# Second chunk's conv and gate weights copied to device memory as bf16, read back by the last chunk

## What was changed

While the second chunk (number 1) runs, each of its `wcv` and `wg1` tiles is also written from the ring to a new bf16 array in device memory, when the load three places behind it is issued. A load that overwrites a copied tile waits for that write as well. The last chunk reads these 16 arrays in place of the float32 ones. Sizes: 8 tiles of 128 x 3072 and 8 of 128 x 2048, 10.5 MB in bf16. All these DMAs are issued by GpSimd's queue.

```diff
--- before.py
+++ after.py
@@ -274,7 +274,18 @@
 
 LANDED = [16 * sum(len(pieces_of(i)) for i in range(k % NW, k + 1, NW)) for k in range(len(LOADS))]
 
-SEMS = (["d_w%d" % i for i in range(NW)] + ["d_x%d" % i for i in range(6)] + ["d_y%d" % i for i in range(6)] +
+
+def kept_as(key):
+
+    return (key[0],) + key[2:] if key[0] in ("wcv", "wg1") else None
+
+
+
+COPIED = [k for k, key in enumerate(LOADS) if kept_as(key) and key[1] == LAST - 1]
+COPY_LANDED = {k: 16 * sum(len(pieces_of(i)) for i in COPIED if i % NW == k % NW and i <= k) for k in COPIED}
+COPY_AFTER = 3
+
+SEMS = (["d_w%d" % i for i in range(NW)] + ["d_b%d" % i for i in range(NW)] + ["d_x%d" % i for i in range(6)] + ["d_y%d" % i for i in range(6)] +
         ["d_t%d" % i for i in range(2)] + ["d_p%d" % i for i in range(3)] +
         ["d_xl0", "d_xl1", "d_id", "d_c", "d_vecA", "d_vecB", "d_att", "d_stc", "d_stf", "d_Dk", "d_Ds", "d_fg", "d_gb1", "d_gb2",
          "d_pn", "d_okc", "d_ovc", "d_vc", "d_kc", "d_ok", "d_ov", "d_oc", "d_of",
@@ -322,6 +333,9 @@
     wmix_t = din("wmix_t", [2, 128, 4096])
     wup_t = din("wup_t", [NJF, 128, 2048])
     wdn_t = [[din("wdn_t%d%d" % (h, p), [128, (b - a) * 512]) for p, (a, b) in enumerate(DOWN_JF)] for h in range(2)]
+
+    kept = {kept_as(LOADS[k]): nc.dram_tensor("kept_" + "_".join(str(i) for i in kept_as(LOADS[k])), [128, size_of(LOADS[k])], BF16,
+                                              kind="Internal").ap() for k in COPIED}
 
     y_d = dout("y", [TT_ALL, D])
     o_conv = dout("o_conv", [128, 8 * 34])
@@ -1626,6 +1640,14 @@
 
             e.dma_start(out=ident_b[:], in_=ident_d).then_inc(S["d_id"], 16)
             todo = list(range(len(UNITS)))
+            to_copy = list(COPIED)
+
+            def copy_back(k):
+
+                e.wait_ge(S["d_w%d" % (k % NW)], LANDED[k])
+                for a, b in pieces_of(k):
+                    e.dma_start(out=kept[kept_as(LOADS[k])][:, a:b], in_=ring[:, RING_AT[k] + a:RING_AT[k] + b]).then_inc(S["d_b%d" % (k % NW)], 16)
+
             for k, key in enumerate(LOADS):
 
                 while todo and RING_OVER[k] and at("place", "N", todo[0]) <= max(at("place", i) for i in RING_OVER[k]):
@@ -1636,7 +1658,17 @@
 
                 if key[0] == "wup" and key[2] in (2, 4):
                     mod_ready(e, 2, key[1], 3 if key[2] == 2 else ntiles(key[1]) - 1)
-                src = source(key)
+                while to_copy and (to_copy[0] <= k - COPY_AFTER or to_copy[0] in RING_OVER[k]):
+                    copy_back(to_copy.pop(0))
+                for i in RING_OVER[k]:
+                    if i in COPY_LANDED:
+                        e.wait_ge(S["d_b%d" % (i % NW)], COPY_LANDED[i])
+                if kept_as(key) and key[1] == LAST:
+                    first = KOF[(key[0], LAST - 1) + key[2:]]
+                    e.wait_ge(S["d_b%d" % (first % NW)], COPY_LANDED[first])
+                    src = kept[kept_as(key)]
+                else:
+                    src = source(key)
                 for a, b in pieces_of(k):
                     e.dma_start(out=ring[:, RING_AT[k] + a:RING_AT[k] + b], in_=src[:, a:b]).then_inc(S["d_w%d" % (k % NW)], 16)
                 if key == ("wk", 0):
```

## The program it belongs to

```python
h = _rmsnorm(x, norm1_g) * (1.0 + sc1) + sh1
proj = h @ w_in                                  # 1024 -> 6656
b_gate, c_gate, xa, q, k, v, ga, gb = jnp.split(proj, cuts, axis=-1)
u = c_gate * xa
uc, new_conv = _causal_conv(u, conv_buf, conv_w)
ya = (b_gate * uc) @ w_conv_out
o, k_state, v_state = attend(q, k, v, sinks)     # window 128, 16 heads
yb = o @ w_attn_out
mixed = jax.nn.sigmoid(ga) * ya + jax.nn.sigmoid(gb) * yb
x = x + g1 * (mixed @ w_mix_out)
h2 = _rmsnorm(x, norm2_g) * (1.0 + sc2) + sh2
a, val = jnp.split(h2 @ w_up, 2, axis=-1)
ac, new_ffn = _causal_conv(a, ffn_buf, ffn_conv_w)
x = x + g2 * ((gelu(ac) * val) @ w_down)
```

## Baseline

| | us |
|---|---|
| median of 3 runs | 1401.33 (1382.81 to 1404.97) |
| the profiled execution | 1399.31, span 1397.8 on core 1 |
| spans of the eight cores | 1358.2 to 1397.8 |
| TensorE busy | 1197.2 (86%) |
| VectorE, ScalarE, GpSimd busy | 674.1, 604.1, 351.1 |
| device memory, read and written in the span | 274.04 MB, 13.89 MB |
| middle stage of the second chunk, about | 575 to 790 |
| middle stage of the last chunk, about | 985 to 1216 |
| turn of attention weights to landing, median, 575 to 700 / whole span | 8.5 / 8.3 |

### Its profile

One profiled execution on the slowest core, in us unless ns is written; L12 is line 12 of the kernel. 1 busy time (PEld: TensorE's weight loads), 2 busy tenths in 40 slices (PEclk: granted clock), 3 DMA queues, 4 the chain that ended last, 5 costly groups with the idle time before them and its releaser, 6 DMA issues.

```text
span 1397.8 us, 25833 instructions; the slowest of 8 cores (1358.2 to 1397.8 us)
## 1 busy us (share of the span) xinstructions
PE 1197.2 (86%) x7944; PEld 652.9 (47%) x7944; DVE 674.1 (48%) x1363; ACT 604.1 (43%) x1575; POOL 351.1 (25%) x600
## 2 busy tenths in 40 slices
PE   1687589999899997789999799999947687979997
PEld 1444344554466544445455366644523344535543
DVE  0244344427566335456444666634623542467644
ACT  3333234524555623445551565551523353166622
POOL 1044344610100000455560011011324353001110
PEclk9998789999999998999999999999979799999999
DMA  9898998965897583899776686597999669558673
GB/s 170 151 186 128 62 120 144 131 112 110 122 176 145 120 156 48 163 189 180 122 125 109 93 149 109 93 149 118 150 130 137 109 103 133 104 98 148 112 130 106
DMA packets 131139, 179.58 MB, mean 128 GB/s; under 512 B 89088, under 2 KB 92160, under 8 KB 130816
## 3 DMA queue, kind: packets, MB, share of 16 engines
q0 software_dynamic: 38944, 126.59, 57.7%
q1 hardware_dynamic: 86784, 29.10, 18.0%
q10 hardware_dynamic: 5280, 22.25, 5.0%
HBM read 274.04 MB, written 13.89 MB: 206 GB/s over the span
## 4 chain that ended last, share of the span: by engine, by line
PE 65%; DMA 19%; DVE 5%; ACT 4%; issue 4%; POOL 2%; DVEq 0%; ACTq 0%; SPq 0%; POOLq 0%
PE ps L499 51%; PE ps L864 10%; DMA PT<-tmp 6%; DMA ring<-wcv_t 3%; DMA ring<-wq_t 3%; ACT xn L999 2%; DMA ring<-wadaT_t 2%; DMA PT<-P 2%; DVE smx L1337 1%; DMA ring<-wdn_t 1%; DVE sn L1333 1%; POOL tmp L1619 1%; DMA PnT<-Pn 1%; PE ps L583 1%; ACT sn L900 1%
## 5 line engine op out<-in xcount | busy, mean ns | idle before, releaser
L499 PE MATMUL ps<-hT,ring 128*128 128x512 bf16 (+2 forms) x4512 | 751.4, 326 | 89.4 <-DMA ring<-wcv_t 30.8
L499 PEld LDWEIGHTS ps<-hT,ring 128*128 128x128 bf16 x4512 | 414.1, 100 | 399.0 <-issue 141.3
L999 ACT ACTIVATE xn<-sn,smx,att_sb 128x193 bf16<-128x193 f32 (+1 forms) x272 | 145.9, 540 | 108.0 <-DVE smx L1340 107.9
L864 PE MATMUL ps<-ring,arena 128*128 128x512 bf16 x748 | 162.4, 379 | 3.8 <-DMA ring<-wdn_t 3.8
L1619 POOL TENSOR_SCALAR tmp<-xn,smx 128x192 bf16<-128x192 bf16 (+1 forms) x184 | 135.2, 746 | 29.6 <-DMA PT<-tmp 19.7
L499 PE MATMUL ps<-arena,ring 128*128 128x512 bf16 (+2 forms) x768 | 127.6, 318 | 1.8 <-DVE gp L1254 1.8
L1489 DVE SCALAR_TENSOR_TENSOR C_sb<-uext,vecB_sb,C_sb 128x512 f32<-128x512 bf16 (+1 forms) x110 | 70.8, 644 | 98.7 <-ACT C_sb L1103 98.4
L864 PEld LDWEIGHTS ps<-ring,arena 128*128 128x128 bf16 x748 | 73.0, 98 | 92.0 <-issue 5.1
L1641 POOL DMA_DIRECT2D ring<-wup_t x66 | 34.9, 529 | 316.0 <-PE ps L499 213.4
L1094 ACT ACTIVATE uext<-ps 128x512 bf16<-128x512 f32 (+1 forms) x110 | 56.6, 514 | 123.4 <-PE ps L499 123.3
L900 ACT ACTIVATE sn<-x 128x1024 bf16<-128x1024 f32 x40 | 42.1, 1052 | 150.5 <-DVE x L1265 130.9
(11 more groups left out here) (127 smaller groups left out, 1040.8 us busy)
## 6 DMA issues: line engine op xcount, KB each, us to landing
ring<-wup_t POOLq DMA_DIRECT2D x66, 512.0 KB, 7.5
ring<-wcv_t POOLq DMA_DIRECT2D x24, 512.0 KB, 13.2
ring<-wg_t POOLq DMA_DIRECT2D x24, 512.0 KB, 6.9
ring<-wdn_t POOLq DMA_DIRECT2D x24, 512.0 KB, 6.9
ring<-wadaT_t POOLq DMA_DIRECT2D x16, 512.0 KB, 15.2
ring<-wq_t POOLq DMA_DIRECT2D x12, 512.0 KB, 12.5
ring<-wcv_t POOLq DMA_DIRECT2D x24, 256.0 KB, 15.3
ring<-wgb_t POOLq DMA_DIRECT2D x12, 512.0 KB, 7.3
```

The costliest lines, as they stand in the source:

```text
L499: ins = e.matmul(ps[:, b, 0:n], lhsT=lhs(kc), rhs=rhs(kc), start=(kc == 0), stop=(kc == 7))
L864: ins = e.matmul(ps[:, tt, 0:512], lhsT=AR[:, jf, tt * 128:(tt + 1) * 128], rhs=wv[:, jf - a, :], start=(jf == 0), stop=(jf == NJF - 1))
L999: ins = e.activation(out=ex[slot][:, i, 0:hi], in_=sn[slot][:, i, 0:hi], func=AF.Exp, scale=scale, bias=smx[:, slot, 3, i:i + 1], accum_ou ...
```

## Expected

TensorE was taken to bound most of the kernel, the DMA engines the last chunk's conv stage. Minus 18 us there and plus 8 us in the second chunk gave minus 10 us: 1391 us, range 1371 to 1410 us.

## On the chip

Slower: a run takes 3.7% more time than it did.

The changed kernel took 1444.26 us (median of 4 runs, 1430.42 to 1459.17) against 1403.15 us before on the same chip: ratio 1.037, 95% interval 1.030 to 1.045. It is slower. The profiled execution took 1438.94 us, with a span of 1437.4 us on core 6; the eight spans are 1401.1 to 1437.4 us. Medians over all executions can hold a few in which one die ran at a lower clock throughout; the ratios leave them out, and where it matters the lowest time stands beside the median.

What follows compares the result with a forecast made beforehand.

Steps and rivals of the forecast that it cites:

- That a bf16 load frees the last chunk's DMA engines: Last chunk's conv stage: bf16 copies free about 34 us of DMA; 14 us fewer waits, 4 us from clock: minus 18 us.
- That the conv tiles' writes cost 8 us: Second chunk, DMA engines 90 to 98% busy: 6.3 MB of writes, 20 us of DMA, delay turns and loads; 8 us charged.
- That the gate tiles' writes cost nothing, since their stretch was 67% busy: Second chunk: gate weights' writes fall where the DMA engines are 67% busy and cost nothing.
- The other side: Second chunk: GpSimd stalls some 3 us at each of eight conv tiles, normalises late; 30 us lost against 18 saved, 1413 us.

## Review

### Why the prediction was wrong

The prediction was 1391 us, 10 us faster, in a range of 1371 to 1410 us; measured were 1444.26 us against 1403.15, ratio 1.037 (1.030 to 1.045).

**The main cause.** The 10.5 MB of bf16 copies written in the second chunk's middle stage share the 16 DMA engines with the DMA transposes that turn the attention weights. A turn went from 8.5 us to 22.7 us from issue to landing, TensorE waited 61.7 us for turns where it had waited 4.6, and the stage grew from 237.7 to 298.8 us (median of the cores). The last chunk gave back 19.3 us. Writing as many bytes at the same places with no wait attached, and float32 loads in the last chunk, still made the stage 286.4 us long, 48.7 us more than before (whole time 1474.87 us in the lowest run against a median of 1391.32); the waits with a sixteenth of the bytes cost nothing (ratio 1.001); the unwaited writes moved behind the attention work left the stage at 240.0 us.

**That a bf16 load frees the last chunk's DMA engines: right.** Forecast were 18 us of gain, 14 from waits and 4 from the clock. The stage went from 228.8 to 209.5 us, 19.3 us. As the median of the cores TensorE's waits for turns fell from 16.6 to 4.9 us and its busy time from 185.9 to 181.6 us, at a granted clock of 0.96 in place of 0.90 on the slowest core; the DMA share fell from 91 to 68%. With the writes kept and the last chunk set back to float32 it took 226.9 us, so the loads made the difference. That the sum came so close has some luck in it: it took half of the waits of one core, core 1, with no reason given for the half, and that core gained 36 us, 245 to 209. The 27.5 us of a turn was the median of three; over the whole stage it was 8.9 us, and is 6.0 now.

**That the conv tiles' writes cost 8 us: the step that failed.** The 8 us were set against 6.7 us of idle TensorE, as a share of a load of 20 us. Two things were missing. First, the price of a byte: plain copies were put at 318 GB/s, the rate of another queue over the whole span. In the crowded stage the cast and copy queue went from 9.49 MB in 45.3% of 125 us (56.6 us of all engines) to 18.80 MB in 59.8% of 185 us (110.6 us): 9.3 MB more for 54 us more, 172 GB/s, about the 168 GB/s of the casts before. Second, what the bytes do to their neighbours: the packets of the turns were as many as before (13,760 and 13,600) but their recorded times add up to 38.7% of 185 us, 71.6 us, where they had been 27.0% of 125 us, 33.8 us. A packet was on record for 83 ns in place of 40 (71.6 us x 16 / 13,760; 33.8 us x 16 / 13,600). As all queues' shares add up to 111% there, these times overlap and hold waiting beside others; they are no measure of an engine's own work. A count of added bytes leaves this out. A page of the Trainium skill bears on it: "DMA: Bandwidth & Descriptors", section "Queues, rings and completion order", says that each DMA engine takes turns, packet by packet, between the queues that have work for it. By that rule the turns slow down when another queue has more work waiting. The trace agrees in the direction, 40 and 83 ns, and does not show the turn-taking itself. Which part of a packet's longer time is such turn-taking and which is device memory, no run here separates.

**That the gate tiles' writes cost nothing, since their stretch was 67% busy: wrong.** Written and read back alone, they lengthened the second chunk's stage by 14.6 us and shortened the last one's by 0.5. They went out from 645 us on and not in that stretch alone, and the 67% from 700 to 780 us was the mean of 83% in its first half and 51% in its second. Attention turns were still under way, and landed later: a median of 8.5 to 11.1 us on the eight cores in place of 6.5 to 7.8. By difference, which was not run by itself, the conv tiles account for the other 46.5 of the 61.1 us.

**The other side, as forecast: half of it.** It said that GpSimd would stall for copies, some 3 us at each of eight tiles, normalise late and give back 30 us, ending at 1413 us. The stall came in that size: 22.2 us on the slowest core, 23.9 us as the median of the cores, and the chain of waits shows copies of 15.86 and 17.25 us. But the loss was twice as large, and with the waits taken away most of it stayed. Against the kernel before, with float32 loads in the last chunk, the stage grew by 70.4 us with the waits (308.1 us) and by 48.7 us without (286.4 us). So the stall may stand for about a third of that growth; whether it does, or the spread from one execution to the next, is open. That late normalising by itself can cost is suggested by the run with reads in place of writes: GpSimd stood 51 us before reads as the median of the cores, turns landed in 8.3 us in place of 7.2 over the stage, and the stage grew by 27.6 us.

**Why it is so steep (argued, not run).** The normalised weights have three buffers. While a turn lands in 8.5 us, a buffer is back before it is wanted: GpSimd waited 1.4 us for turns. At 22.7 us and 3.0 us of normalising, three units cannot go faster than 8.6 us each, which is about the pace of the stage before (24 units in some 185 us, 7.7 us each). From there on each further microsecond of turn goes into the stage: GpSimd waited 45.6 us for turns, TensorE idled, and its clock in the stretch fell from 0.95 to 0.87. This is part of the account only: 24 units at 8.6 in place of 7.7 us are 22 us of the 61. More buffers were not tried.

### What to carry to other kernels

A DMA that nobody waits for still costs, if the same engines carry one that somebody does: look up the latency of the small transfers on the chain (here DMA transposes, 8.5 us) and how much of it the buffers hide, before adding bulk traffic beside them, and do not price the bulk by its bytes alone. Place spare traffic by what else is in flight and not by the mean DMA share: 10.5 MB of writes that nobody waits for cost 48.7 us of stage time beside the attention turns and about 15 us in the up and down projections. Price a saving and its cost in their own stages (here 19.3 us in one, 61.1 us in the other): the whole page, with almost the same queue shares before and after, shows neither. And when an experiment swaps one kind of traffic for another, look at the waits that the swap brings with it: the reads here came with 51 us of waits of GpSimd, and so did not settle whether it matters that the traffic was writes.

### What the runs showed of the hardware

- A DMA transpose's packets were on record for longer, 83 ns each in place of 40, without a byte more of their own, when 9.3 MB more of writes stood beside them. Times of packets overlap in the profile: the queues' shares added up to 111% there.
- Loads that cast from float32 and copies of bf16 were not far apart where the engines were crowded (172 GB/s for the added writes, 168 GB/s for the casts before, by the packets' recorded times), but far apart where they were not: in the last chunk the queue landed 7.93 MB in 28.9% of 95 us, 289 GB/s, with the conv and gate tiles as bf16, and 6.63 MB in 64.8% of 90 us, 114 GB/s, with casts.
- With 8.4 MB of plain reads, issued one at a time, DMA transposes landed in 6.8 to 9.6 us on seven cores and 15.5 us on the eighth, against 6.5 to 7.8 us before; with the 10.5 MB of writes in 19.7 to 27.7 us on the eight. The reads were fewer and never two at once, so this does not compare reads with writes.
- The Trainium skill, "DMA: Bandwidth & Descriptors", section "Issuing engines are not separate DMA queues", says that DMAs run on the same 16 engines whoever issues them. The trace agrees: the writes went out from GpSimd's queue, and SyncE's transposes (8.5 to 22.7 us) and ScalarE's row loads (`x<-xin`, 7.5 to 13.2 us) both slowed.
